# Lent rows of the first expert table and a two-bank expert sum in a streaming encoder block

## What was changed

Three things change. Of the repeated choices in tiles 8 to 31 of the first table, those whose owner lies in tiles 0 to 27 and that are the first of their token to ask that tile are no longer fetched: a matmul with a selection matrix puts the owner's row beside the asking token in PSUM, a quarter of the row on each strip, VectorE multiplies it with the token (`lent_dots`), and a matmul with ones adds the quarters up. Tiles 8 to 31 wait for the new row numbers. The slot of a u tile below 28 is released by its dot and by its lending matmul. GELU and weighting now run once, on transposed hidden values, and the product of a dot goes to a buffer of its own.

The expert sum lies in two banks of 256 columns; a mean after tile 28 is taken as the centre, so that one matmul brings both last statistics. The result is stored in two halves on two queues.

```diff
+HQ = QW // 2
+NEAR = 2 * 16 - 4
+LENT_FROM = 8
+LENT_TO = 28
+def on_pe(unit):
+    return unit[0] != "u" or unit[1] < LENT_TO
...
@@ slot release, loads of the first table, stores
                 if before[0] == "u":
                     eng.wait_ge(dots_done, before[1] + 1)
-                else:
+                if on_pe(before):
                     eng.wait_ge(unit_done, USED[before])
...
-            sp.dma_start(out, LN_OUT).then_inc(out_done, 16)
+            sp.dma_start(out[:, 0:HQ], LN_OUT[:, 0:HQ]).then_inc(out_done, 16)
...
+                if j == LENT_FROM:
+                    pool.wait_ge(urows_ready, 1)
                 wait_slot(pool, n)
+                rows = IDS[:, 0, j:j + 1] if j < LENT_FROM else UIDS[:, j:j + 1]
                 pool.indirect_dma_start(
                     RING[:, n % SLOTS, :], None, a["peer_u"],
-                    bass.IndirectOffsetOnAxis(ap=IDS[:, j // TOPK, j % TOPK:j % TOPK + 1], axis=0),
+                    bass.IndirectOffsetOnAxis(ap=rows, axis=0),
+                    bounds_check=EXPERTS - 1, oob_is_err=False,
                 ).then_inc(expert_in[n % SLOTS], 16)
@@ tensor
-                if k == KD - 2:
+                if k == KD - 3:
                     pe.wait_ge(owner_ready, 1)
                     pe.wait_ge(all_ids, 8)
...
+                if k == KD - 2:
+                    pe.wait_ge(asked_ready, 1)
+                    for n in range(2):
+                        r = mm(PS[:, COUNT_BANK + n, 0:TOPK * LENT_TO], EARLIER,
+                               LOOSE[:, n * TOPK:(n + 1) * TOPK, :].rearrange("p t j -> p (t j)"),
+                               start=True, stop=True)
+                    r.then_inc(earlier_mm, 1)
+            pe.wait_ge(lent_ready, 1)
+            turn_strips(OWNH[:, :], TURN_LENT).then_inc(lent_turned, 1)
+            pe.wait_ge(spread_ready, 1)
+            for t in range(T):
+                r = mm(PS[:, LSEL_BANKS[t // TOPK], (t % TOPK) * LENT_TO:(t % TOPK + 1) * LENT_TO],
+                       SPREADS[t // TOPK][:, t % TOPK, :], LENT[:, t, :], start=True, stop=True)
...
+            pe.wait_ge(lsel_act, 2)
+            for j in range(LENT_TO):
+                if j >= 2:
+                    pe.wait_ge(lent_read, j - 1)
+                quad(("u", j), LSEL[:, j, :], LENT_BANKS[j % 2], True, True)
...
+            def rows_out(j, signals):
+                unit = ("vexp", j)
+                wait_unit(pe, unit)
+                for half in range(2):
+                    for n in range(NQ):
+                        at = n * QW + half * HQ
+                        r = mm(EXPERT[n * T:(n + 1) * T, half, :], SEL[:, j, :],
+                               RING[:, slot_of(unit), at:at + HQ], start=False, stop=(j == TILES - 1),
+                               skip_group_check=True)
+                    if signals[half] is not None:
+                        r.then_inc(signals[half], 1)
...
+                if j == NEAR + 1:
+                    pe.wait_ge(near_read, 1)
+                rows_out(j, (last_half if j == TILES - 1 else None, unit_done))
+                if j == NEAR + 1:
+                    mm(PS[:, NEAR_BANK, 0:1], SAME_T, MV[:, 0, 0:1], start=True, stop=True).then_inc(near_mm, 1)
+            pe.wait_ge(stat_ready, 3)
+            mm(PS[:, STAT_BANK, 0:2], SAME_T, DEV[:, :], start=True, stop=True).then_inc(stat_mm, 1)
@@ vector
+            def lent_dots(first, end):
+                for k in range(first, end):
+                    dve.wait_ge(unit_done, USED["u", k])
+                    if k:
+                        dve.wait_ge(lent_read, k)
+                    v.scalar_tensor_tensor(out=BIAS[:, :, :].rearrange("p h k -> p (h k)"), in0=PS[:, LENT_BANKS[k % 2], :], scalar=1.0,
+                                           in1=X1[:, :], op0=ALU.mult, op1=ALU.mult,
+                                           accum_out=PH[:, k:k + 1]).then_inc(lent_read, 1)
+            lent = 0
             for j in range(TILES):
                 unit = ("u", j)
                 wait_unit(dve, unit)
-                u = RING[:, slot_of(unit), :]
-                v.scalar_tensor_tensor(out=u, in0=u, scalar=1.0, in1=XREP, op0=ALU.mult, op1=ALU.mult,
-                                       accum_out=H[:, j:j + 1]).then_inc(dots_done, 1)
+                if j:
+                    dve.wait_ge(dots_done, j)
+                v.scalar_tensor_tensor(out=PRODUCT, in0=RING[:, slot_of(unit), :], scalar=1.0, in1=XREP,
+                                       op0=ALU.mult, op1=ALU.mult, accum_out=H[:, j:j + 1]).then_inc(dots_done, 1)
+                due = max(0, min(j, LENT_TO, (j - 4) * 4 // 3))
+                lent_dots(lent, due)
+                lent = due
...
+            near_mean()
+            centre()
+            last_layer_norm(EXPERT, LN_OUT)
...
+            def last_layer_norm(x, dst):
...
+                for half, signal in ((0, out_half), (1, out_ready)):
+                    cols = slice(half * HQ, (half + 1) * HQ)
+                    v.scalar_tensor_tensor(out=dst[:, cols], in0=dst[:, cols], scalar=RS[:, 0:1], in1=offset[:, cols],
+                                           op0=ALU.mult, op1=ALU.add).then_inc(signal, 1)
```

More of the change, by code:

```diff
@@ L78 @@
 AT = {unit: n for n, unit in enumerate(STREAM)}
+LENT_FROM = 8
+LENT_TO = 28
+def on_pe(unit):
+    return unit[0] != "u" or unit[1] < LENT_TO
 USED = {}
 for _unit in STREAM:
-    USED[_unit] = len([1 for x in USED if x[0] != "u"]) + (_unit[0] != "u")
+    USED[_unit] = len([1 for x in USED if on_pe(x)]) + on_pe(_unit)
 DENSE = len([1 for x in STREAM if x[0] not in ("u", "vexp")])
@@ L205, in hybrid_block_kernel @@
         DEV = sb("mean_dev", [P, 2])
+        CTR = sb("centre", [P, 1])
         SB = [sb(f"probs{br}", [P, 2, S]) for br in range(2)]
@@ L231, in hybrid_block_kernel @@
         VIDS = sb("second_table_rows", [P, TILES], U32)
+        UIDS = sb("first_table_rows", [P, TILES], U32)
+        GATET = sb("gates_t", [P, T])
+        OWNH = sb("own_hidden_t", [P, T])
+        LENTH = sb("lent_hidden_t", [P, T])
+        HT = sb("hidden_t", [P, T])
+        PH = sb("lent_parts", [P, LENT_TO])
         IDS = sb("experts", [P, 2, TOPK], U32)
@@ L235, in hybrid_block_kernel @@
         H = sb("hidden", [P, TILES])
-        GE = sb("gelu", [P, TILES])
-        WGT = sb("expert_weight", [P, TILES])
+        GE = sb("gelu_t", [P, T])
+        WGT = sb("expert_weight_t", [P, T])
         def part(tensor, pattern, word, *shape):
@@ L262, in hybrid_block_kernel @@
         WHICH = part(XT[:, :, :], "p k s -> p (k s)", TILES * T, T, TILES)
+        LENT = part(XT[:, :, :], "p k s -> p (k s)", 2 * TILES * T, T, LENT_TO)
+        LSEL = part(XT[:, :, :], "p k s -> p (k s)", 3 * TILES * T, LENT_TO, T)
+        LOOSE = part(XT[:, :, :], "p k s -> p (k s)", 0, T, LENT_TO)
         ALLIDS = XT.rearrange("p k s -> p (k s)")
@@ L270, in hybrid_block_kernel @@
         FIRSTF, ROWF = (part(X[:, 1, :], "p c -> p c", n * TILES, TILES) for n in range(2))
-        OWNER = part(X[:, 1, :], "p c -> p c", 2 * TILES, 2, TILES)
-        OWNERT = part(X[:, 1, :], "p c -> p c", 4 * TILES, 2, TILES)
+        OWNER = part(X[:, 1, :], "p c -> p c", 2 * TILES, 3, TILES)
+        OWNERT = part(X[:, 1, :], "p c -> p c", 5 * TILES, 3, TILES)
+        EARLIER = part(X[:, 1, :], "p c -> p c", QW, P)
+        PRODUCT = X[:, 1, :]
         EQ = part(X[:, 1, :], "p c -> p c", QW, 2 * TOPK, TOPK).rearrange("p (f a) b -> p f a b", f=2)
@@ L286, in hybrid_block_kernel @@
         BPOOL_BANK, BATTN_BANK, TURN_BANK = 7, 2, 3
+        NEAR_BANK = 3
         WOUT_BANK, STAT_BANK, WQ_BANK, PEER_BANK = 0, 6, 7, 6
@@ L289, in hybrid_block_kernel @@
         PLEW_BANK, PLEG_BANK, EXPERT_BANK = 4, 5, 0
+        EXPERT = PS[:, EXPERT_BANK:EXPERT_BANK + 2, 0:HQ]
         ID_BANKS = (0, 1, 2, 3, 6, 7, 0, 1)
-        OWNER_BANK, SEL_BANKS = 7, (1, 2)
+        OWNER_BANK, SEL_BANKS = 7, (2, 4)
+        COUNT_BANK, LSEL_BANKS, LENT_BANKS, LENTH_BANKS = 2, (0, 1), (3, 6), (2, 4)
+        TURN_LENT, TURN_GATE, TURN_H = 3 * TILES, 4 * TILES, 5 * TILES
         raw_in = [sem(f"raw_in{s}") for s in range(SLOTS)]
@@ L328, in hybrid_block_kernel @@
         peer_mm = sem("peer_mm")
+        last_half = sem("last_half")
+        near_mm = sem("near_mm")
         table_ready = sem("table_ready")
@@ L370, in hybrid_block_kernel @@
         x1_ready = sem("x1_ready")
+        near_read = sem("near_read")
+        out_half = sem("out_half")
         rep_dve = sem("rep_dve")
@@ L381, in hybrid_block_kernel @@
         spread_ready = sem("spread_ready")
-        weights_ready = sem("weights_ready")
-        weights_turned = sem("weights_turned")
+        asked_ready = sem("asked_ready")
+        earlier_mm = sem("earlier_mm")
+        lent_ready = sem("lent_ready")
+        lent_turned = sem("lent_turned")
+        urows_ready = sem("urows_ready")
+        lsel_mm = sem("lsel_mm")
+        lsel_act = sem("lsel_act")
+        lent_read = sem("lent_read")
```

(151 more changed lines are left out.)

44 lines of the change are left out of this document (16 added, 28 removed).

## The program it belongs to

```python
def peer_layer(x, wq, keys1, keys2, u_tab, v_tab):      # 16384 experts, D_MODEL 2048
    ...
    vals, pos = lax.top_k(cand, PEER_TOPK)              # 8 heads x 16 experts a token
    ids = jnp.take_along_axis(cidx, pos, axis=-1)
    gates = jax.nn.softmax(vals, axis=-1)
    ...
    def one_block(args):
        xb, ib, gb = args
        ug = jnp.take(u_tab, ib, axis=0)
        vg = jnp.take(v_tab, ib, axis=0)
        h = jnp.einsum('td,tkd->tk', xb, ug)
        a = (jax.nn.gelu(h.astype(jnp.float32), approximate=False) * gb).astype(xb.dtype)
        return jnp.einsum('tk,tkd->td', a, vg)
...
        f = peer_layer(x, peer_wq[i], peer_keys1[i], peer_keys2[i], peer_u[i], peer_v[i])
        e = jax.nn.sigmoid(jnp.einsum('bsd,de->bse', x, ple_gate_w[i])) * jnp.einsum('bsc,cd->bsd', p[i], ple_w[i])
        x = layer_norm(ALPHA * x + f + e, ln2_g[i], ln2_b[i])
```

## Baseline

| what | value |
|---|---|
| median of three runs | 618.96 us |
| profiled execution, its own time | 621.37 us |
| its span on the slowest core (core 2) | 619.6 us |
| spans of the eight cores | 613.9 to 619.6 us |
| PE busy | 377.8 us (61%) |
| DVE busy | 159.4 us (26%) |
| POOL busy | 172.2 us (28%) |
| moved by DMA | 203.08 MB, mean 328 GB/s |
| share of the chain that ended last | DMA 68%, PE 23%, DVE 4% |

### One profiled run, no edit

The page is one execution under the profiler, slowest core; times in us unless marked ns, Lnnn a source line. Parts: engine busy times, 40 slices in busy tenths (PEclk is TensorE's granted clock), DMA queues, the critical chain, the costliest instruction groups (busy, mean ns, idle before and its releaser), DMA issues.

```text
span 619.6 us, 5149 instructions; the slowest of 8 cores (613.9 to 619.6 us)
## 1 busy us (share of the span) xinstructions
PE 377.8 (61%) x2202; PEld 146.8 (24%) x2202; DVE 159.4 (26%) x282; ACT 58.7 (9%) x127; POOL 172.2 (28%) x206
## 2 busy tenths in 40 slices
PE   0779999897859985565656666863000100985764
PEld 0423665564503360010011002110000000820000
DVE  3500000000131210000020006596777877100002
ACT  0202100000212213000001002621000000100000
POOL 6111112112111121112112111234793577054000
PEclk9998989899867885557557556686555555576567
DMA  8999999999999999999999999999999999999980
GB/s 222 343 348 344 323 339 342 347 341 343 315 349 351 345 341 322 337 349 346 342 344 324 345 340 343 345 346 324 335 337 349 341 345 319 343 337 345 341 279 39
DMA packets 30062, 203.08 MB, mean 328 GB/s; under 512 B 4624, under 2 KB 5020, under 8 KB 5664
## 3 DMA queue, kind: packets, MB, share of 16 engines
q0 software_dynamic: 28656, 201.77, 95.7%
q10 hardware_dynamic: 1240, 0.73, 0.4%
q1 hardware_dynamic: 144, 0.26, 0.1%
HBM read 207.30 MB, written 0.26 MB: 335 GB/s over the span
## 4 chain that ended last, share of the span: by engine, by line
DMA 68%; PE 23%; DVE 4%; issue 2%; POOL 1%; ACT 1%; POOLq 0%; DVEq 0%
DMA ring<-in_peer_u,experts 14%; DMA ring<-in_peer_v,second_table_rows 10%; DMA ring<-in_gate 7%; DMA ring<-in_pleg 7%; DMA ring<-in_battn 7%; DMA ring<-in_wout 6%; DMA ring<-in_wq 6%; DMA ring<-in_k 6%; PE ps L485 6%; DMA ring<-in_poolq 5%; PE ps L659 3%; PE ps L562 3%; PE ps L788 2%; PE ps L539 2%; PE ps L499 1%
## 5 line engine op out<-in xcount | busy, mean ns | idle before, releaser
L1190 DVE SCALAR_TENSOR_TENSOR ring<-ring,x_rows 128x2048 f32<-128x2048 f32 x32 | 73.2, 2292 | 22.1 <-DMA ring<-in_peer_u,experts 22.1
L485 PE MATMUL ps<-ring,probs 128*32 128x512 f32 x256 | 52.0, 908 | 28.7 <-DMA ring<-in_wq 14.9
L562 PE MATMUL ps<-x_t,ring 128*128 128x256 f32 x256 | 60.6, 397 | 9.5 <-DMA ring<-in_k 9.5
L459 POOL DMA_INDIRECT ring<-in_peer_u,experts x32 | 49.4, 1543 | 50.7 <-PE ps L485 26.5
L468 POOL DMA_INDIRECT ring<-in_peer_v,second_table_rows x32 | 49.6, 1550 | 46.6 <-PE ps L485 26.6
L485 PE MATMUL ps<-ring,x_t 128*32 128x512 f32 x256 | 48.7, 873 | 21.7 <-DMA ring<-in_peer_v,second_table_rows 19.0
L562 PEld LDWEIGHTS ps<-x_t,ring 128*128 128x128 f32 x256 | 50.4, 200 | 22.7 <-DMA ring<-in_k 14.1
L485 PE MATMUL ps<-ring,own_t 128*32 128x512 f32 x256 | 40.7, 737 | 9.7 <-DMA ring<-in_gate 9.7
L716 PE MATMUL ps<-probs,consts 128*128 128x512 f32 x2 | 2.1, 1142 | 61.0 <-DVE probs L1176 61.0
L485 PE MATMUL ps<-ring,k_t 128*32 128x512 f32 x128 | 26.6, 931 | 17.1 <-DMA ring<-in_wout 17.1
L434 POOL DMA_DIRECT2D ring<-in_gate x32 | 17.0, 530 | 65.8 <-PE ps L562 27.2
(11 more groups left out here) (215 smaller groups left out, 378.4 us busy)
## 6 DMA issues: line engine op xcount, KB each, us to landing
ring<-in_gate POOLq DMA_DIRECT2D x32, 1024.0 KB, 41.4
ring<-in_poolq POOLq DMA_DIRECT2D x16, 1024.0 KB, 31.7
ring<-in_wout POOLq DMA_DIRECT2D x16, 1024.0 KB, 44.0
ring<-in_wq POOLq DMA_DIRECT2D x16, 1024.0 KB, 44.7
ring<-in_pleg POOLq DMA_DIRECT2D x16, 1024.0 KB, 44.4
ring<-in_k POOLq DMA_DIRECT2D x8, 1024.0 KB, 39.2
ring<-in_bpool POOLq DMA_DIRECT2D x8, 1024.0 KB, 37.9
ring<-in_v POOLq DMA_DIRECT2D x8, 1024.0 KB, 43.8
```

Of the source, the lines that this page charges most:

```text
L459: pool.indirect_dma_start(RING[:, n % SLOTS, :], None, a["peer_u"], bass.IndirectOffsetOnAxis(ap=IDS[:, j // TOPK, j % TOPK:j % TOPK + 1], ...
L485: r = mm(PS[n * T:(n + 1) * T, bank, :], stationary, RING[:, s, n * QW:(n + 1) * QW], start=start, stop=stop, skip_group_check=True)
L562: r = mm(PS[:, K_BANKS + h // 2, (h % 2) * S:(h % 2 + 1) * S], RING[:, slot_of(unit), c:c + VD], XT[:, k, :], start=(k == 0 and h % 2 == 0 ...
L1190: v.scalar_tensor_tensor(out=u, in0=u, scalar=1.0, in1=XREP, op0=ALU.mult, op1=ALU.mult, accum_out=H[:, j:j + 1]).then_inc(dots_done, 1)
```

## Forecast, written ahead of the run

Transfers were taken to bound the kernel where the change acts. 618.96 - 7 (skipped rows) - 0.8 (end) + 1 (transfers running dry) = 612.2 us, range 606.5 to 618.5.

## Timing with the edit

Change in run time: -0.89%.

The kernel after takes 613.87 us (median of four runs, 613.12 to 614.09) against 619.18 us for the kernel before in the same comparison: ratio 0.9911, 95% interval 0.989 to 0.9933. That is 5.3 us faster. The forecast was 612.2 us with a range of 606.5 to 618.5.

The account below looks back on a forecast made before the run.

Parts of the forecast that it names:

- Bytes count: Where the change acts, transfers bound the kernel: the software queue holds its engines for 95.7% of the span.
- What the rows are worth: First table: two thirds of the repeats are lent, worth 7 us; skipping in the second table was read as 10.5 us.
- VectorE becomes the limit: First table's dots: products cost 22 us, sums some 5, start about 5 us later; last dot ends near 538, not 526.
- the second table starts late: The second table's matmuls start near 555 us instead of 543.
- Tile 14 of the second table: Last tile that fits the ring before the matmuls start; used at 566.93 us before, should land near 560.
- One microsecond for transfers running dry: Second table's loads: transfers should just not run dry; 1 us is allowed for it.
- the late row numbers: Tiles 8 to 31 get their row numbers late; tiles already queued cover this.
- The end: One statistics matmul of 0.59 us and its turn go, halves overlap, three small operations are added: 0.8 us less.
- The strongest way to slower: Products over a microsecond each block GpSimd's issues; first stage ends near 556, ring drains some 12 us; about 623 us.

## Afterwards

### Why the prediction was right, and which of its steps were not

**The main cause.** The kernel is 5.3 us faster (619.18 to 613.87 us) because about 390 rows of the first table per core are no longer fetched while the transfers bound it: with all rows fetched again and every other part of the change in place, it took 620.51 us. So the skipped rows are worth 6.6 us, and the rest of the change costs 1.3 us. With nearly as many rows skipped evenly (16 in each of tiles 8 to 31, one in every 8 partitions) it took 611.97 us, so some 1.9 us of the possible gain are lost to where the kernel's own rows lie.

**Bytes count: right.** The forecast held that the transfers set the end in both expert stages. The queue is busy for 95.7% of the span before and after, and the last tile's matmul still waits for its load.

**What the rows are worth: right in size, partly by luck.** Skipping in the second table had been read as 10.5 us, two thirds of its repeats were estimated to be lent, and 7 us put down; measured 6.6. No row stood behind the two thirds. Core 4 lends 392 rows (3.21 MB less); counting the repeats in the inputs by the kernel's rule gives 588 on that core, so 392 is two thirds. The price of 10.5 us fits, it seems, because it came from a stage that skips rows of the same kind: by the 3.05 us that a full tile of 128 rows took, 588 rows would be an estimated 14.0 us, and 392 rows 9.3. The two stages got 0.75 and 0.71 of that. The forecast did not say why. For the first table the runs show it: 384 rows skipped evenly were worth 8.5 us (620.51 to 611.97), of 9.2 by the same estimate, and the kernel after gets 1.9 us less, because its rows do not lie evenly. That the second table loses its part in the same way was not tested.

Rows can lie unevenly over the cores or within a core. The spans of the eight cores tell the two apart. Averaged over cores and runs, a core took 608.5 us in the kernel after and 606.6 with the evenly skipped rows, and the slowest core lay 3.4 and 3.3 us above that mean. So nearly all of the 1.9 us lies within the cores. There, with the same 384 rows all in partitions 0 to 63, the kernel took 613.97 us, 2.0 us more than with the even rule. Of the kernel's own rows, a token may ask each tile once, and the lowest strip (32 partitions) asks first, so most lent rows lie in the low partitions: counted by the rule, 244 of core 4's 392 lie in partitions 0 to 63. On the last tile, averaged over the eight cores, the mean engine lands 8.0 us earlier than with all rows fetched (593.9 against 601.9), the last one only 6.2 us earlier (600.1 against 606.3); with the even rule the last one lands at 598.0. The even rule also skips 16 rows in each tile, where the kernel lends more in some tiles than in others, so the share of the engines alone was not isolated. Over the cores, core 2 lends only 2.82 MB, 344 rows, and was the slowest core in three of the four runs.

```profile
q0 software_dynamic: 28656, 198.95, 96.1%
```

That is the queue of core 2 in the kernel after. 48 rows fewer than core 4 are an estimated 1.1 us, at 3.05 us for a tile of 128 rows. Yet the slowest core is hardly farther above the mean than with the even rule, where all cores skip the same number.

The Trainium skill, page "DMA: Bandwidth & Descriptors", section "The descriptor swizzle", says that of a transfer to 128 partitions engines 0 to 7 write partitions 0 to 63, each in two groups of four that lie 32 apart, and engines 8 to 15 the rest. The trace agrees as far as it goes: with rows skipped in the lower half alone, eight engines reported the first table's last tile at 498.9 to 502.4 us and eight at 514.4 to 521.0. It does not name the engines.

**VectorE becomes the limit: right; the second table starts late: missed.** The forecast put so much new work on VectorE that the last dot of the first table would end near 538 us instead of 526, and the second table's matmuls start near 555 instead of 543. VectorE did lose its slack: its idle time ahead of the dots fell from 22.1 to 0.7 us. But averaged over the cores the last dot starts only 1.4 us later than before (523.0 against 521.6) and the matmuls 1.8 us later (542.5 against 540.7). The new work was over-sized. The forecast made its stage 102 us long (97, less 22 idle, plus 22 and 5); on core 4 it was 94.5 (431.93 to 526.46). A product was taken as 0.8 us and adds 0.61 (446.16 to 446.77), 17 us for all 28 instead of 22. The operations that sum the lent parts take 3.4 us and a wait of 1.2, not 5. Some 3.7 us of other work that stood among the old dots now runs ahead of the first dot. And the stage starts 3.1 us later on average instead of 5, a figure for which the forecast gave no row. So the old waits for tiles absorbed the new work almost exactly. Tile 14 of the second table was forecast to be used near 560 us instead of 566.93; core 4 used it at 560.78, and the average over the cores fell from 565.0 to 559.8.

**One microsecond for transfers running dry: that did not happen, and another cost took its place.** The DMA share stays at 1.00 from 440 to 520 us and at 0.99 from there to 590 on core 4, so the transfers did not run dry, and the late row numbers were covered by the tiles already queued, as forecast. What the change costs beside its bytes is 1.3 us net, where the sum had 0.2 (1 less 0.8 at the end). It is not the late row numbers: issuing tiles 8 to 31 without waiting for them, all rows still fetched, took 620.31 us against 618.86 for the kernel before. Without the lending matmuls and products as well it took 619.65 us, ratio 1.001 (0.9993 to 1.0027), which by the slowest core decides nothing. By the average over all cores and runs it took 615.3 us against 614.5 before, and 615.4 with the lending work. Single runs differ by about 0.5 us in this average. So, as far as these runs tell, most of the cost is still there without that work, and its source is open.

**The end: right in sign, a little smaller.** 0.8 us had been forecast; from the last tile's matmul to the end it is now 8.1 us instead of 8.6 on the average of the cores.

**The strongest way to slower did not occur.** It needed lent products of over a microsecond each, which would hold up the issues of GpSimd until the ring ran dry; they add 0.61 us, and the DMA engines stayed busy.

As the terms were measured: 619.18 + 1.3 (work and end) - 8.5 (384 rows, evenly) + 1.9 (their uneven place) = 613.9 us; the terms are differences of these same runs, so this sum is no check of its own. The forecast came within 1.7 us; the microsecond of added work that it did not have is most of that.

### What to carry to other kernels

Where transfers bound a stage, price a skipped row from a stage of the same kernel that already skips: that price, 7 us against 6.6 measured, held a loss that the mean of the bytes does not show. Then ask on which DMA engines and cores the skipped rows lie. Here 384 rows were worth 9.2 us by their share of a full tile, 8.5 when skipped evenly, and the kernel's own 392 rows gave 1.9 less than that. Work added to an engine that waits for tiles is free up to the time that it waits; add the new work up against that idle time (22.1 us before, 0.7 after) and do not take the pace of one pair of instructions for the pace of the stage (2.83 against 3.09 us a tile).

### What the runs showed of the hardware that was not expected

The engines do not keep a fixed pace. With all 16 busy they move 21.1 GB/s each (338 GB/s in total); from 590 to 600 us on core 4, with less than half of their time in use, the busy ones move 24.6 to 26.3 GB/s each in the three kernels that skip rows. So the last engine finishes earlier even when others do the skipping: with every skipped row in one half of the partitions the last engine of core 4 ended at 603.2 us instead of 607.5, and the average over the cores was 601.9 instead of 606.3. The Trainium skill, page "DMA: Bandwidth & Descriptors", section "Specifications", gives about 27 GiB/s for one engine and about 358 GB/s of HBM for a core; the measured 26.3 GB/s of one engine and 338 GB/s of the core lie below these. That would fit a limit shared by the 16 engines while all are busy; no run here shows where that limit sits.
